# Splitting 640 columns as 512 and 128 instead of 320 and 320, and identity products ahead of the first tile

### What does this kernel compute?

```python
for l in range(DEPTH):                      # DEPTH = 2
    h = rmsnorm(x, norm_g[l])
    proj = jnp.einsum('bsd,de->bse', h, w_in[l])
    qa, ka, va, za, qb, kb, vb, zb, ga, gb = jnp.split(proj, split_idx, axis=-1)
    ya = chunked_relbias_attention(qa, ka, va, rel_bias[l])       # 8 heads, wide band
    ya = jnp.einsum('bse,ed->bsd', ya * jax.nn.silu(za), w_a_out[l])
    yb = sliding_window_sink_gqa(rope(qb), rope(kb), vb, sinks[l])
    yb = jnp.einsum('bse,ed->bsd', yb * jax.nn.silu(zb), w_b_out[l])
    merged = jax.nn.sigmoid(ga) * ya + jax.nn.sigmoid(gb) * yb
    x = x + jnp.einsum('bsd,de->bse', merged, w_out[l])
return rmsnorm(x, final_g)
```

### Which lines change?

The gates and the branch products take their 640 columns as 0 to 512 and 512 to 640, the latter in the second of two adjacent banks. The activations and the VectorE operations that read them take the 640 columns as one run. TensorE multiplies the identity with itself 16 times before the first transposes and 16 times after them; nobody reads the result.

```diff
-        GA, BA, GB, BB = [acc[:, 2 * i:2 * i + 2, 0:320] for i in (0, 1, 3, 2)]
+        GA, BA, GB, BB = [flat(i)[:, 0:NB] for i in (0, 1, 3, 2)]
+        WIDE = ((0, 512), (512, NB))
...
-                        for h in range(2):
-                            mov = h_cols(h)
+                        for a, b in WIDE:
                             for k in range(KC):
-                                mm = mm3((GA, GB)[br][:, h, :], w_one(n, k), [v[:, k, :] for v in mov], k == 0, k == KC - 1)
+                                mm = mm3((GA, GB)[br][:, a:b], w_one(n, k), [v[:, k, a:b] for v in hTb], k == 0, k == KC - 1)
...
-                        for h in range(2):
+                        for a, b in WIDE:
                             for k in range(4):
-                                mov = [v[:, 4 * br + k, 320 * h:320 * h + 320] for v in yg[0]]
-                                mm = mm3((BA, BB)[br][:, h, :], w_one(n, 4 * br + k), mov, k == 0, k == 3)
+                                mov = [v[:, 4 * br + k, a:b] for v in yg[0]]
+                                mm = mm3((BA, BB)[br][:, a:b], w_one(n, 4 * br + k), mov, k == 0, k == 3)
...
+            def keep_busy(times):
+
+                for _ in range(times):
+                    pe.matmul(acc[:, 7, 0:P], ident[:, :], ident[:, :], start=True, stop=True)
+
             pe.wait_ge(ident_s, 2)
+            keep_busy(16)
             h_transposes(0, 0)
+            keep_busy(16)
             piece(V_FIRST[0][0], 0, KC)
...
-                    act.activation(halves(gate[br][:, :]), (GA, GB)[br], ACT.Tanh, scale=0.5).then_inc(sig_done, 1)
+                    act.activation(gate[br][:, :], (GA, GB)[br], ACT.Tanh, scale=0.5).then_inc(sig_done, 1)
...
-                    dve.scalar_tensor_tensor(out=halves(gate[1][:, :] if br else m), in0=halves(gate[br][:, :]), scalar=1.0,
+                    dve.scalar_tensor_tensor(out=gate[1][:, :] if br else m, in0=gate[br][:, :], scalar=1.0,
                                              in1=(BA, BB)[br], op0=ALU.add, op1=ALU.mult).then_inc(mm_done, 1)
```

More of the change, by code:

```diff
@@ L482, in h_cols @@
             return [h[:, :, 320 * half:320 * half + 320] for h in hTb]
-        def halves(ap):
-            return ap.rearrange("p (n c) -> p n c", n=2)
         def bank(n):
```

### What did one profiled run look like?

One profiled execution on the slowest core, in us unless ns is written; L12 is line 12 of the kernel. 1 busy time (PEld: TensorE's weight loads), 2 busy tenths in 40 slices (PEclk: granted clock), 3 DMA queues, 4 the chain that ended last, 5 costly groups with the idle time before them and its releaser, 6 DMA issues.

```text
span 846.9 us, 13726 instructions; the slowest of 8 cores (834.5 to 846.9 us)
## 1 busy us (share of the span) xinstructions
PE 762.4 (90%) x5444; PEld 747.9 (88%) x5444; DVE 421.2 (50%) x989; ACT 302.3 (36%) x729; POOL 358.2 (42%) x314
## 2 busy tenths in 40 slices
PE   3899989899899688999999999999998998788696
PEld 3899989899799688999999999999998987778685
DVE  4765766544566576777611111112137355576732
ACT  3534656434344444555311111112122342455412
POOL 1314533324321454668645445443633254367800
PEclk9999999899899799999999999999999999999999
DMA  8224242102001121112123222226122334254770
GB/s 256 96 86 155 74 139 68 41 17 76 25 3 49 50 74 52 50 52 61 65 75 100 75 75 76 75 75 233 63 71 81 130 109 166 84 186 151 249 273 26
DMA packets 25264, 81.75 MB, mean 97 GB/s; under 512 B 3792, under 2 KB 3792, under 8 KB 25200
## 3 DMA queue, kind: packets, MB, share of 16 engines
q1 hardware_dynamic: 25200, 80.86, 28.7%
HBM read 80.28 MB, written 5.82 MB: 102 GB/s over the span
## 4 chain that ended last, share of the span: by engine, by line
PE 72%; DVE 16%; ACT 6%; issue 3%; DMA 1%; SPq 0%; DVEq 0%; ACTq 0%
PE acc L780 19%; PE acc L781 19%; PE acc L782 19%; DVE w_lo L1354 2%; PE acc L891 2%; PE acc L1034 2%; PE acc L906 2%; PE acc L1023 2%; DVE s L1446 1%; PE acc L912 1%; PE acc L866 1%; PE acc L861 1%; DMA w_raw<-weights 1%; ACT w_hi L1066 1%; ACT pt L1174 1%
## 5 line engine op out<-in xcount | busy, mean ns | idle before, releaser
L684 POOL TENSOR_TENSOR w_lo<-w_raw,w_hi 128x1024 fp32r<-128x1024 f32 x79 | 192.7, 2439 | 6.6
L780 PE MATMUL acc<-hTb,w_hi 128*128 128x320 f32 x576 | 179.8, 312 | 5.9 <-DVE qb L1389 5.1
L781 PE MATMUL acc<-hTb,w_hi 128*128 128x320 f32 x576 | 179.2, 311 | 0.0
L782 PE MATMUL acc<-hTb,w_lo 128*128 128x320 f32 x576 | 179.1, 311 | 0.0
L678 POOL TENSOR_SCALAR w_hi<-w_raw 128x1024 fp32r<-128x1024 f32 x79 | 88.3, 1118 | 181.6 <-DMA w_raw<-weights 174.8
L780 PE MATMUL acc<-w_hi,hTb 128*128 128x256 f32 x424 | 125.3, 295 | 9.6 <-DVE hTb L1347 9.4
L782 PE MATMUL acc<-w_hi,hTb 128*128 128x256 f32 x424 | 123.7, 292 | 0.0
L781 PE MATMUL acc<-w_lo,hTb 128*128 128x256 f32 x424 | 123.6, 292 | 0.0
L780 PEld LDWEIGHTS acc<-hTb,w_hi 128*128 128x128 f32 x576 | 109.5, 190 | 6.4 <-issue 6.3
L733 POOL TENSOR_SCALAR s<-s,small 128x640 f32<-128x640 f32 (+1 forms) x48 | 37.7, 786 | 176.9 <-DVE small L1463 176.9
L781 PEld LDWEIGHTS acc<-hTb,w_hi 128*128 128x128 f32 x576 | 109.3, 190 | 0.0
(11 more groups left out here) (193 smaller groups left out, 1581.8 us busy)
## 6 DMA issues: line engine op xcount, KB each, us to landing
w_raw<-weights SPq DMA_DIRECT2D x112, 512.0 KB, 4.3
bias<-bias_dram SPq DMA_DIRECT2D x16, 320.0 KB, 4.1
xt<-x SPq DMA_DIRECT2D x8, 512.0 KB, 13.5
bias_dram<-ext_dram SPq DMA_DIRECT2D x1, 2560.0 KB
xr<-x SPq DMA_DIRECT2D x5, 512.0 KB, 6.4
wx_raw<-weights SPq DMA_DIRECT2D x4, 512.0 KB, 7.5
bias_dram<-ext_dram SPq DMA_DIRECT2D x1, 1600.0 KB
norm_row<-norm_g SPq DMA_DIRECT2D x2, 512.0 KB, 5.8
```

What stands on the lines that cost most here:

```text
L684: pool.tensor_tensor(lo, raw, hi.bitcast(F32), ALU.subtract).then_inc(lo_pool, 1)
L780: pe.matmul(dst, stat[0], mov[0], start=first, stop=False)
L781: pe.matmul(dst, stat[0], mov[1], start=False, stop=False)
L782: return pe.matmul(dst, stat[1], mov[0], start=False, stop=last)
```

### How long did it take before?

| | |
|---|---|
| time, median of 3 runs | 850.43 us (843.76 to 860.96) |
| profiled execution | 848.67 us; span of its slowest core 846.9 us |
| TensorE products, busy | 762.4 us (90%), 5444 |
| TensorE weight loads, busy | 747.9 us (88%), 5444 |
| VectorE / ScalarE / GpSimd busy | 50% / 36% / 42% |
| chain that ended last | TensorE 72%, VectorE 16%, ScalarE 6% |
| gates' tanh (ScalarE) | 411.3 to 566.2 us, 16 of 705 ns |

### What was expected?

The prediction took TensorE to set the pace, never idle in the first layer's gates and branch products. It summed 850 us + 25 for unhidden weight loads - 2 at the start = 873 us, range 862 to 881.

### What happened to the run time?

Run time went up by 3.3%.

The changed kernel takes 878.55 us (median of 4 runs, 871.23 to 931.0), against 855.69 us for the kernel before in the same runs; the ratio is 1.0334, with a 95% interval of 1.0283 to 1.0384. That is 28 us at 850 us, all of it a loss. Ratios compare fast runs alone: in some executions the cores of a die run at a lower granted clock and take longer, and these are in the medians, which is why the two medians differ by only 23 us.

The account below looks back on a forecast made before the run.

Parts of the forecast that it names:

- The cause: Gates and branch products, first layer: weight loads start 110 ns apart, longer than 128 columns flow, so a 128 costs 110 ns.
- Back to back: Gates and branches: the new order runs 24 or 12 products of 128 in succession, so their loads are no longer hidden.
- the size of the sum: Whole kernel: 850 us, plus 25 for the pairs, less 2 at the start, makes 873 us.
- the pair: Gates and branches: a 512 and a 128 take 223 + 110 = 333 ns, 44 more than two of 320; 25 us over 576.
- The second term: Kernel start: identity products raise the clock level, about 2 us less, if what follows does not wait for loads.
- The 12 ns: TensorE products: some 12 ns of each do not depend on its width, while 64 columns cost 26 ns.
- The rival of the prediction: Gates and branches: loads overlap better in long runs, a 128 costs 66 ns, total 848 us; within 2% was given 0.13.
- The start: First piece: identity products in idle time let products of 256 columns run at the higher clock level, about 2 us less.
- The prediction's 210: Kernel start, 16.16 to 20.36 us: products of 256 columns come 210 ns apart, against 118 later, at the lower clock level.

### Why was the prediction right in its cause and short in its size?

**The main cause.** Every product on TensorE here has its own weight tile, and loading 128 columns of weights takes 110 ns, one load ahead at most: through the stage loads start about 110 ns apart at the closest, and the next one when the product ahead of its own has its turn (230 ns apart under products of 512). Two products of 320 columns (147 ns each) hide their loads; a product of 128 (60 ns of flow) cannot, so a pair of 512 and 128 takes 342 ns where two of 320 took 293. With 576 pairs this is 27.9 us, the whole loss: the split alone measured 1.0336 of the kernel before, and with the weights of the narrow products cut to 64 columns (which leaves out half of their results) the same split measured 1.0015. The Trainium skill, page "TensorE: Matmul & The Clock Gate", section "LDWEIGHTS (loading the stationary operand)", puts a load at the number of its columns over 1.2 in ns, which makes an estimate of 107 ns for 128; the trace agrees, with 110 ns between loads. The same page of the Trainium skill, section "Back-to-back issue gap", gives 81 ns as the sustained distance of products of 128 columns; here it is 111 ns with 128 weight columns and 60 ns with 64, and the measurement decides.

**The cause was read rightly from the kernel before.** Two neighbouring products of 128 in the attention showed loads 110 ns apart, and the forecast charged a 128 with 110 ns; the changed kernel has 109.2 ns, the mean over a run of 24.

**"Back to back" was the wrong reason for it.** The prediction tied the 110 ns to runs of 24 and 12 narrow products one behind the other. With wide and narrow products in turns a block still takes 24.47 us, against 24.60 in runs and 21.11 before. A load waits for the product ahead of its own, so in turns the load for the 512 has nothing but the short 128, 60 ns, to hide behind. For the time it made no difference; for a repair by order it would have misled.

**The step that failed is the size of the sum: 23 us of loss were forecast, 28 measured.** Two of its terms were off. The larger is the pair: 44 ns more was forecast, 48 measured. The prediction took 144.4 ns for a product of 320 and 223 ns for one of 512 from counts in windows of 20 us. Such a count includes products that only reach into the window, so the distance comes out too small. By starts, 320 columns cost 147 ns, so two cost 293 instead of 289 ns, and the wide run of a gate costs 231.7 ns a product, which includes 300 ns to the second start where the engine comes from narrow products. The new pair is 231.7 + 109.2 = 341 ns instead of 333. Over 576 pairs that makes 28 us instead of 25. Part of this is luck: the old pair was taken too short as well, by 4 ns, which hid half of the error in the new one. (The 12 ns that it says do not depend on the width are 14 by its own numbers, 118.3 less four times 26.1; the sum does not use them.) The second term is the 2 us subtracted for the start, which the time does not show: 1.0334 with the identity products and 1.0336 with the split alone.

**The rival of the prediction fell.** That loads overlap better in long runs, so that a 128 costs 66 ns, is refuted by the 111 ns inside the runs.

**The start behaves as said and is too small to be seen in the time.** The prediction wanted the first piece at the higher clock level, for 2 us. The identity products run while TensorE would be idle, and the products of the first piece come 123 ns apart instead of 213. (The prediction's 210 is 4.20 us over 20; from 16.16 to 20.36 us there are 19 steps, the first of them 350 ns long.) About 2 us are left at the first gate, and the kernel with the identity products alone measured 0.9993 (0.9954 to 1.0032), which neither shows nor excludes a gain of 2 us.

What stays open is why some cores run the part behind the last merge at a lower granted clock and take up to 10 us longer for it. The changed kernel has two such cores in its profile; the split of 384 and 256, which costs nothing in time, has four.

### What carries over to other kernels?

When every product brings its own weights, compare the product's flow with its weight load, not only the sum of columns: here a product cheaper than 110 ns (128 and 192 columns were run) is charged 110 ns, and 256 columns, 119 ns, are enough to hide the load. So divide columns evenly, or at least so that no part falls below that width; 320 and 320, or 384 and 256, cost the same (21.11 and 21.10 us a block), and 512 and 128 cost 48 ns more for each pair. Read the distance of products from their starts in the timeline, not from a count in a window.

### What was not expected of the hardware?

- The order of wide and narrow products does not matter (24.47 us a block in turns, 24.60 in runs): a long product does not store up loads, since only one runs ahead: in turns the load for the next 512 starts with the 128, 230 ns after the load before it, with no other load between them.
- A load of 64 weight columns lets products of 128 columns follow each other every 60 ns; with 128 weight columns it is 111 ns, for products of 128 and of 192 alike. The first of such a run, loaded under a wide product, is followed after 57 ns with 128 columns and 87 ns with 192.
- At the start products came 213 ns apart that later came 120 ns apart, while the profile gave the granted clock as 1.00 throughout.
